# The input projection's 1,280 tokens in pieces of 428, 428 and 424 columns instead of 512, 512 and 256

## The diff under test

It replaces the boundaries of the three pieces. The loops, the order of the matmuls, their number, the banks and the number of columns in all stay. ScalarE's copies of the sums use the same boundaries.

```diff
-    THIRDS = ((0, 512), (512, 512), (1024, 256))
+    THIRDS = ((0, 428), (428, 428), (856, 424))
```

## What the kernel has to compute

```python
def mixer_proj(h, w_in):
    B, T = h.shape[:2]
    p = h @ w_in
    q, k, v, u = jnp.split(p, [NA_WIDTH, 2 * NA_WIDTH, 3 * NA_WIDTH], axis=-1)
    ...
h = modulate(rms_norm(ys, norm_mix[l]), m_lat[0], m_lat[1])
q, k, v, u = mixer_proj(h, w_in[l])
```

## Where the time went without the edit

| what | before |
|---|---|
| median of 3 runs | 3983.79 us |
| profiled execution, its own time | 3979.4 us |
| span of the profile | 3977.7 us |
| TensorE matmul busy | 3770.9 us (95%) |
| TensorE weight loads busy | 3263.9 us (82%) |
| VectorE busy | 2454.7 us (62%) |
| ScalarE busy | 1774.6 us (45%) |
| the projection's matmuls (L531), first to last start | 143.3 to 1074.7 us |

### One profiled run, no edit

The page is one execution under the profiler, slowest core; times in us unless marked ns, Lnnn a source line. Parts: engine busy times, 40 slices in busy tenths (PEclk is TensorE's granted clock), DMA queues, the critical chain, the costliest instruction groups (busy, mean ns, idle before and its releaser), DMA issues. The chain is left out here.

```text
span 3977.7 us, 63525 instructions
## 1 busy us (share of the span) xinstructions
PE 3770.9 (95%) x22936; PEld 3263.9 (82%) x22936; DVE 2454.7 (62%) x4637; ACT 1774.6 (45%) x2654; POOL 473.2 (12%) x517
## 2 busy tenths in 40 slices
PE   8999999999989999999997799999999999999992
PEld 4688888888888888888876788888888888898881
DVE  5745555555466666432225677777777777777774
ACT  3611101111267776311104566666666666665553
POOL 0000000000264654010101000000000000000000
PEclk9999999999999999999998899999999999999996
DMA  9434444434555655645417588887888787887786
GB/s 378 145 130 137 131 130 133 131 121 135 179 168 159 189 158 173 257 141 215 142 40 285 186 259 267 262 268 257 267 267 260 253 263 264 260 275 257 257 251 250
DMA packets 556531, 825.31 MB, mean 207 GB/s; under 512 B 24320, under 2 KB 426144, under 8 KB 544672
## 3 DMA queue, kind: packets, MB, share of 16 engines
q1 hardware_dynamic: 532384, 702.27, 53.5%
q0 software_dynamic: 24064, 121.93, 9.4%
HBM read 717.18 MB, written 108.00 MB: 207 GB/s over the span
## 5 line engine op out<-in xcount | busy, mean ns | idle before, releaser
L2159 DVE TENSOR_TENSOR e_wlo<-e_raw,e_whi 128x1024 fp32r<-128x1024 f32 x768 | 905.1, 1219 | 328.1 <-ACT e_whi L2078 325.5
L2296 PE MATMUL ps<-e_xs,e_whi 128*128 128x320 f32 x4096 | 1054.0, 344 | 8.1 <-DVE e_xs L2173 6.9
L2296 PE MATMUL ps<-e_xs,e_wlo 128*128 128x160 f32 x4096 | 934.8, 238 | 0.0
L2078 ACT ACTIVATE e_whi<-e_raw 128x1024 fp32r<-128x1024 f32 x768 | 766.3, 1049 | 287.0 <-DMA e_raw<-in_w_up 118.0
L2296 PEld LDWEIGHTS ps<-e_xs,e_wlo 128*128 128x128 f32 x4096 | 770.3, 191 | 0.7
L2296 PEld LDWEIGHTS ps<-e_xs,e_whi 128*128 128x128 f32 x4096 | 752.8, 188 | 11.7 <-issue 7.3
L2314 PE MATMUL ps<-e_whi,e_h 128*128 128x512 f32 x1024 | 403.7, 394 | 2.5 <-DVE e_h L2199 1.9
L531 PE MATMUL ps<-hhi,p_whi 128*128 128x512 f32 (+1 forms) x1536 | 386.6, 360 | 8.6 <-DVE p_wlo L463 8.6
L481 DVE SCALAR_TENSOR_TENSOR p_acc<-p_modraw,cT,p_acc 128x256 f32<-128x256 f32 x960 | 386.5, 478 | 0.4 <-DMA p_modraw<-in_w_mod 0.4
L531 PE MATMUL ps<-hlo,p_whi 128*128 128x512 f32 (+1 forms) x1536 | 383.7, 358 | 0.0
L531 PE MATMUL ps<-hhi,p_wlo 128*128 128x512 f32 (+1 forms) x1536 | 383.4, 358 | 0.0
(11 more groups left out here) (252 smaller groups left out, 5349.5 us busy)
## 6 DMA issues: line engine op xcount, KB each, us to landing
e_raw<-in_w_gate SPq DMA_DIRECT2D x64, 2048.0 KB, 8.1
e_raw<-in_w_up SPq DMA_DIRECT2D x64, 2048.0 KB, 8.2
e_raw<-in_w_down SPq DMA_DIRECT2D x64, 2048.0 KB, 8.1
p_modraw<-in_w_mod SPq DMA_DIRECT2D x128, 512.0 KB, 3.6
m_raw<-in_w_mod SPq DMA_DIRECT2D x16, 2048.0 KB, 13.2
p_raw<-in_w_in SPq DMA_DIRECT2D x64, 512.0 KB, 4.8
o_raw<-in_w_out SPq DMA_DIRECT2D x16, 2048.0 KB, 8.8
projT<-p_out_st POOLq DMA_DIRECT2D x30, 640.0 KB, 3.4
```

The source lines that it names most:

```text
L2078: nc.scalar.activation(piece(whi, c, q), piece(raw, c, q), ACT.Copy).then_inc(w_hi_made, 1)
L2159: nc.vector.tensor_tensor(piece(wlo, c, q), piece(raw, c, q), piece(whi, c, q).bitcast(F32), ALU.subtract).then_inc(w_lo_made, 1)
L2296: last = nc.tensor.matmul(bank[:, 0:cols], w[:, s, at:at + P], xs[:, k, 0:cols], start=(k == 0 and w is whi), stop=(k == KD - 1 and w is whi))
```

## On the chip

New time over old: 0.9979, so close to no change.

| what | before | after |
|---|---|---|
| median (20 runs each, side by side) | 3983.43 us | 3974.19 us |
| lowest to highest | 3978.27 to 3987.85 | 3969.90 to 3981.55 |
| span of the profile | 3977.7 us | 3970.1 us |
| the projection's matmuls, first to last start | 143.3 to 1074.7 us | 143.0 to 1064.3 us |
| from there to the end of the span | 2903.0 us | 2905.8 us |

The ratio of after to before is 0.9979, with a 95% interval of 0.9973 to 0.9985: 9 us faster, where 23 us were forecast.

What follows compares the result with a forecast made beforehand. TensorE's matmuls bound the projection stage; a trio going from 587 to 571 ns saves 16 ns on 1,536 trios, 25 us, shaded to 23, giving 3,961 us, range 3,948 to 3,988.

Steps and rivals of the forecast that it cites:

- The frame: Projection stage: TensorE, busy without a gap at 2.4 GHz, alone sets its length; what matmuls save reaches the kernel's end.
- the split of the 54 ns: Projection trio before the change: 12 ns over streaming for each 512-wide matmul, 24 together, leaving 30 for the 256-wide one.
- the term for the new pieces: Projection trio after the change: 533 ns streaming plus 36, 12 ns per matmul, 569 ns rounded up to 571.
- The second support: Matmul pairs of 320 and 160 columns elsewhere: 257 ns apart against 200 streaming, 57 over, so narrow matmuls are dear.
- The way to slower: Projection: 30 ns on every matmul narrower than 512; trio 623 ns, kernel about 4,039 us; chance of slower 0.09.
- The straight line: Projection matmul cost linear in width: 196 ns at 428 columns, nothing won; shaded the saving from 25 to 23 us.

## Looking back

### Why the prediction was right in direction and wrong in size

The prediction said 3,961 us, 23 us faster; measured were 3974.19 us, 9 us faster.

**The frame held.** It said that TensorE alone paces the projection and that every nanosecond saved in a trio of matmuls (one product of a weight piece with all 1,280 tokens) reaches the end 1,536 times. The trio went from 586.7 to 580.0 ns (starts of TensorE's matmuls in the two traces), the stage from 931.4 to 921.3 us, and the kernel's median fell by 9.2 us. TensorE had no new wait.

**The step that failed is the split of the 54 ns.** A trio takes 54 ns more than its 1,280 columns need at 2.4 GHz. The prediction took 12 ns for a 512-wide matmul from another stage, where all matmuls are 512 wide, took off two of these, and put the remaining 30 ns on the 256-wide matmul. The start times in the trace of the kernel before show 16, 20 and 17 ns for the pieces of 512, 512 and 256. The narrow piece had no 30 ns to give up. That could have been read before the change: the trace has every start, and a mean of a trio can't say which member is dear. And the term for the new pieces, three times 12 ns, measured 46.7 ns: a matmul of 428 or 424 columns costs 15.6 ns over its streaming on average. The second support, pairs of 320 and 160 columns with 57 ns over their streaming, doesn't bear on 428 columns; four pieces of 320 cost just 13.3 ns each when they were tried in half of the projection.

**The main cause of the measured outcome** is that splitting the tokens nearly equally took only 7 ns off the cost over streaming (53 to 47 ns a trio) and not the 16 that were forecast (54 to 38): 1,536 times 6.7 ns are the 10 us. The 12 ns were themselves 13.3, read through starts printed to a tenth of a microsecond: in that other stage, the output projection, matmuls start 226 or 227 ns apart. With three pieces of 512 the same code took 226.7 ns a matmul, 13.3 over the streaming, and with four pieces of 320 it took 146.7 ns, again 13.3 over. But 13.3 ns did not carry over to 428, 428, 424, which leave 15.6 ns on average.

**Making pieces alike is not what brings the 13.3 ns.** These are all the splits that were run in the projection. The distances are averages of the starts in ns over whole stretches of the stage, so they differ by up to half a nanosecond from readings of the printed lines. A group is all the matmuls of one weight piece in one of the three products. The first few groups, at the lower clock, and the groups next to an interruption are left out.

| pieces | ns between groups, almost the whole stage | over streaming, per matmul | first 48 groups |
|---|---|---|---|
| 512, 512, 256 (before) | 586.7 | 17.8 | same |
| 256, 512, 512 | 586.7 | 17.8 | same |
| 448, 448, 384 | 586.7 | 17.8 | 583 |
| 444, 444, 392 | 586.7 | 17.8 | same |
| 432, 432, 416 | 586.7 | 17.8 | 580 |
| 428, 428, 428 (4 columns twice) | 586.7 | 17.2 | same |
| 432, 432, 432 (16 columns twice) | 588.8 | 16.3 | same |
| 428, 428, 424 (the change) | 580.0 | 15.6 | same |
| 436, 436, 408 | 573.3 | 13.3 | 587, and 48 later ones |
| 512, 512, 512 (256 columns twice) | 680.0 | 13.3 | same |
| 320, 320, 320, 320 (block 0 only) | 586.7 | 13.3 | same, but shorter just after a change of block |

Starts on multiples of 64 or 256 bytes, equal widths and small differences between widths were each tried and each fails as the reason. The three splits with a number of their own in the last column show more: one split can run at two distances within one trace, at the same clock. The distance changed only where a handful of other matmuls interrupted the groups, twice in each chunk of output channels, and then held for 48 groups or more. So how the stream starts again has a part in it, beside the widths; no run tested that by itself. For splits of 1,280 columns the cost of a group over its streaming mostly came out as 40.0, 46.7 or 53.3 ns, which is three, three and a half or four times 13.3: the pieces 512, 512, 256 pay as much in three matmuls as 320, 320, 320, 320 in four. What sets the number stays open. The changed kernel kept its 580.0 ns, and the kernel before its 586.7, through all 16 chunks. The split 436, 436, 408 took the whole kernel from 3976.51 to 3963.07 us, one run of each; whether it holds these 13 us is open too; its stage, 18.5 us shorter, is read from one trace.

**The way to slower** was that a load of 188 ns would not fit beside 178 ns of streaming. It did not come: loads filled 112.7 of 116 us in a steady stretch, up from 99.0, and the matmuls came closer together all the same. With four pieces of 320 columns in half of the projection, matmuls even started 146.7 ns apart, with each load still recorded as 188 ns. So the recorded length of a load is not time that TensorE must spend between two matmuls. The Trainium skill, "TensorE: Matmul & The Clock Gate", section "LDWEIGHTS (loading the stationary operand)", puts a load at its columns divided by 1.2, in ns: an estimate of 107 ns for 128 columns, by that page well within 178 ns. The traces record 188 ns, so for the recorded length the measurement decides; the distances of 146.7 ns, and of 124 ns after a 256-wide matmul, fit loads of 107 ns and do not fit loads of 188 ns taken one after another.

**The straight line** through 225 ns at 512 columns and 137 ns at 256, which gave 196 ns at 428 and no gain at all, came nearer in size (193.3 ns measured), but by luck: its 137 ns were the same wrong remainder, as the trace has 124.

The Trainium skill, same page, section "Back-to-back issue gap", gives N/2.4 + 2.5 ns for an isolated gap, thus an estimate of 216 ns at 512 columns. The matmuls here are not isolated, each comes with its own load, and the measurement decides: with three 512-wide pieces the distance was 226.7 ns.

### What to carry to other kernels

When a group of instructions takes longer than its work, read the start of each member in the trace before saying which one is dear. A cost taken from a stage with another pattern (here 512 after 512) may not hold where widths mix. Where TensorE paces a long stage and the split is free, try several splits on the chip and read the distance between groups over some 18 of them, at more than one place of the stage: among splits of the same 1,280 columns in three it ranged from 573.3 to 586.7 ns, without an order by evenness that would have picked the best, and the best of them ran at 587 ns in two stretches of its own trace.

### What the runs showed of the hardware

- A matmul with its own weight load never cost less than 13.3 ns over its streaming at full clock in the projection, averaged over a stretch of groups with the same split: 226.7 ns for 512 columns, 146.7 for 320.
- Six splits gave the same 586 to 587 ns a trio (256 and 512 in two orders, 448 and 384, 444 and 392, 432 and 416, all 428), though their single distances differ. One with 428, 428, 424 gave 580.0 and one with 436, 436, 408 gave 573.3.
- The distance is not fixed by the widths alone: 436, 436, 408 ran at 573.3 ns but at 587 ns in 96 of its 1,536 trios, and 432, 432, 416 at 580.0 ns in its first 48 trios and at 586.7 ns after them. Each change came where eight other matmuls interrupted the trios.
- One matmul more for a weight piece cost nothing here: four of 320 columns took 586 ns, three of 512, 512 and 256 took 586.7.
- A busy share of weight loads of 97% (112.7 of 116 us) was no sign that loads set the pace: in block 0 with four pieces of 320, matmuls started 146.7 ns apart with loads recorded as 188 ns each.
- At the lower clock a trio had no cost over its streaming. After the wait of 8.6 us (8.4 in the changed kernel) the granted clock was 1.2 GHz for a few microseconds, and 1,280 columns at 1.2 GHz are 1,067 ns. Three trios took 3.20 us both before and after the change, 1,067 ns each. The lines are the busy time of TensorE by stretch (the clock is the 0.50) and its timeline, in the kernel before and then in the changed one:

```profile
144.50:147.80 3.30, 3.30 (x12) 0.50 0.01 2
144.55 1.27 PE L531 MATMUL ps<-hlo,p_whi 128*128 128x512 f32 x3
...
147.75 1.27 PE L531 MATMUL ps<-hlo,p_whi 128*128 128x512 f32 x3
...
144.20:147.50 3.30, 3.30 (x11) 0.50 0.00 2
144.23 1.27 PE L531 MATMUL ps<-hlo,p_whi 128*128 128x428 f32 x3
...
147.43 0.92 PE L531 MATMUL ps<-hlo,p_whi 128*128 128x428 f32 x2
```
